# Decay and removal gates of a recurrent round made one round earlier, squared-key sum in the other side bank

## The diff under test

- The decay and removal gates of pair `k + 2` are made at the end of round `k`, between `project(k, 14)` and `project(k, 15)`, ahead of the output gate of pair `k - 1`. Those of pair 0 are made ahead of the rounds.
- ScalarE loads the sigmoid's table ahead of `keep_solution(k)`, and squares the keys and applies the sigmoids of pair `k + 2` as the last work of round `k`.
- The head sum of the squared keys goes to bank 1. The value flip, also in bank 1, comes after `next_inverse(k, 1)`.
- In bank 0 the turn of the output gate comes behind that of the decay gate.

```diff
-            return [(name, k + ahead) for k in range(-1, NHP + 1) for name, ahead in uses
+            return [(name, k + ahead) for k in range(-2, NHP + 1) for name, ahead in uses
                     if 0 <= k + ahead < NHP]
-        SIDE = {0: [("w", 1), ("kk", 1), ("b_tr", 0), ("akv", 0), ("bonus", 1), ("var", -1),
-                    ("first", 1), ("bsc", 1), ("ksc", 1), ("g", -1)],
-                1: [("a", 1), ("v_tr", 0), ("a_tr", 0), ("akv", 0), ("k_tr", 0), ("first", 1), ("bsc", 1), ("ksc", 1)]}
+        SIDE = {0: [("b_tr", 0), ("akv", 0), ("bonus", 1), ("var", -1),
+                    ("first", 1), ("bsc", 1), ("ksc", 1), ("w", 2), ("g", -1)],
+                1: [("kk", 1), ("v_tr", 0), ("a_tr", 0), ("akv", 0), ("k_tr", 0), ("first", 1), ("bsc", 1), ("ksc", 1),
+                    ("a", 2)]}
...
             def key_norm_ready(hp):
-                fill(0, "kk", hp)
+                fill(1, "kk", hp)
                 pe.wait_ge(s["kk_sq"], hp + 1)
...
# TensorE (sum_piece and head_sum now take the bank: 1 for the squared keys, 0 else)
+            gates(0)
             for k in range(-1, NHP + 1):
                 here, after, before = 0 <= k < NHP, k + 1 < NHP, k >= 1
                 if after:
-                    gates(k + 1)
-                if after:
                     key_norm_ready(k + 1)
...
                 if here:
+                    next_inverse(k, 1)
                     value_flip(k)
-                    next_inverse(k, 1)
...
                 project(k, 14)
+                if k + 2 < NHP:
+                    gates(k + 2)
+                    project(k, 15)
                 if before:
                     output_gate(k - 1)
-                project(k, 15)
+                if k + 2 >= NHP:
+                    project(k, 15)
...
# ScalarE
+            key_squares(0)
+            gates(0)
             for k in range(-1, NHP + 1):
-                if after:
-                    key_squares(k + 1)
-                    gates(k + 1)
...
                 if here:
+                    keep_inverse(k, 1)
                     keep_value(k)
-                    keep_inverse(k, 1)
...
+                if k + 2 < NHP:
+                    nc.scalar.preload_act_table_set("sigmoid_and_others")
                 if here:
                     keep_solution(k)
                     keep_transitions(k)
                     keep_readout(k)
+                if k + 2 < NHP:
+                    key_squares(k + 2)
+                    gates(k + 2)
...
# VectorE
             def key_norm(hp):
                 dve.wait_ge(s["kk_ps"], hp + 1)
-                free(TS(f(O_RN), banks[0][:, :], 1e-24, None, ALU.max), 0)
+                free(TS(f(O_RN), banks[1][:, :], 1e-24, None, ALU.max), 1)
```

More of the change, by code:

```diff
@@ L668, in variance_ready, with head_sum, sum_piece @@
                 pe.wait_ge(s["y_sq"], hp + 1)
-            def head_sum(off, done):
-                mm(banks[0][:, :], con(C_HEAD), f(off)).then_inc(s[done], 1)
-            def sum_piece(off, done, q, h):
+            def head_sum(b, off, done):
+                mm(banks[b][:, :], con(C_HEAD), f(off)).then_inc(s[done], 1)
+            def sum_piece(b, off, done, q, h):
                 at = (2 * q + h) * CH
                 for e in range(2):
-                    last = mm(banks[0][CH * e:CH * (e + 1), at:at + CH], half(O_CON + C_HEAD + e * CH, e), half(off + at, e))
+                    last = mm(banks[b][CH * e:CH * (e + 1), at:at + CH], half(O_CON + C_HEAD + e * CH, e), half(off + at, e))
                 if (q, h) == (NT - 1, 1):
@@ L910, in _ @@
                 if after:
-                    gates(k + 1)
-                if after:
                     key_norm_ready(k + 1)
                 if here:
-                    off_diagonal(k, 1, (lambda q, h: sum_piece(O_Q1, "kk_ps", q, h)) if after else None)
+                    off_diagonal(k, 1, (lambda q, h: sum_piece(1, O_Q1, "kk_ps", q, h)) if after else None)
                 elif after:
-                    head_sum(O_Q1, "kk_ps")
+                    head_sum(1, O_Q1, "kk_ps")
                 if before:
@@ L953, in _ @@
                 if here:
-                    off_diagonal(k, 4, (lambda q, h: sum_piece(O_Q1, "bonus_ps", q, h)) if after else None)
+                    off_diagonal(k, 4, (lambda q, h: sum_piece(0, O_Q1, "bonus_ps", q, h)) if after else None)
                 elif after:
-                    head_sum(O_Q1, "bonus_ps")
+                    head_sum(0, O_Q1, "bonus_ps")
                 if before:
@@ L965, in _ @@
                 if here:
-                    off_diagonal(k, 5, (lambda q, h: sum_piece(O_Y, "var_ps", q, h)) if before else None)
+                    off_diagonal(k, 5, (lambda q, h: sum_piece(0, O_Y, "var_ps", q, h)) if before else None)
                 elif before:
-                    head_sum(O_Y, "var_ps")
+                    head_sum(0, O_Y, "var_ps")
                 project(k, 8)
@@ L1285, in key_norm @@
             def key_norm(hp):
-                side_read(act, 0, "kk", hp)
+                side_read(act, 1, "kk", hp)
                 A(f(O_RN), f(O_RN), ACT.Ln, scale=65536.0).then_inc(s["kk_ln"], 1)
```

## The program it belongs to

```python
w = -jax.nn.softplus(-(w0 + jnp.tanh(xw @ w1) @ w2)) - 0.5
decay = jnp.exp(-jnp.exp(w.astype(jnp.float32)))
a = jax.nn.sigmoid(a0 + (xa @ a1) @ a2)
g = jax.nn.sigmoid(xg @ g1) @ g2
kk = heads(k * k_k)
kk = kk * lax.rsqrt(jnp.maximum(jnp.sum(kk * kk, axis=-1, keepdims=True), 1e-24))
k = k * (1.0 + (a - 1.0) * k_a)
y = rwkv7_scan(rh, decay.reshape(B, S, H, N), kh, vh, -kk, kk * ah)
# rwkv7_scan, one step:
#   sa = state @ a_t
#   state = state * w_t + sa * b_t^T + v_t k_t^T ;  y_t = state @ r_t
...
out = ((y + bonus.reshape(B, S, D)) * g).astype(h.dtype) @ w_o
```

## Where the time went without the edit

| | |
|---|---|
| time, median of 3 runs | 1908.83 us (1908.17 to 1909.96) |
| profiled execution: own time, span | 1911.89 us, 1910.1 us |
| TensorE busy, whole span | 1822.3 us (95%) |
| stretch of the rounds, 115 to 538 us | 423.00 us |
| in it: TensorE busy, granted clock | 378.70 us, 0.95 |
| in it: VectorE, ScalarE, GpSimd busy | 206.27, 152.52, 128.26 us |

### Profiler output for the unedited kernel

How to read it: one execution, slowest core, us unless ns; L and a number is a source line. 1 busy time by engine, 2 the same in 40 slices (tenths; PEclk the granted TensorE clock), 3 DMA queues, 4 the chain that set the end, 5 groups by cost and what they waited for, 6 DMA issues and landing times.

```text
span 1910.1 us, 36221 instructions
## 1 busy us (share of the span) xinstructions
PE 1822.3 (95%) x15618; PEld 1382.3 (72%) x15618; DVE 916.8 (48%) x1561; ACT 771.9 (40%) x1310; POOL 194.0 (10%) x172
## 2 busy tenths in 40 slices
PE   8988999988999999999999999999999799999999
PEld 3745655555558888888887777777777688888887
DVE  6624555555444444433454654654654454444322
ACT  4333444443233222222456655655665532222211
POOL 0022333333000000000011111111111000000000
PEclk9988999998999999999999999999999899999999
DMA  3271011102013332333322222222222123333322
GB/s 115 84 249 47 28 31 30 31 28 83 28 55 111 94 98 95 100 99 100 99 78 78 78 67 80 81 63 87 78 67 67 45 90 100 98 100 100 99 93 95
DMA packets 57542, 155.01 MB, mean 81 GB/s; under 512 B 5591, under 2 KB 22535, under 8 KB 57384
## 3 DMA queue, kind: packets, MB, share of 16 engines
q1 hardware_dynamic: 57288, 152.63, 25.4%
q10 hardware_dynamic: 96, 0.07, 0.0%
HBM read 150.51 MB, written 11.61 MB: 85 GB/s over the span
## 4 chain that ended last, share of the span: by engine, by line
PE 67%; ACT 4%; issue 1%; DVE 1%; ACTq 0%; DVEq 0%
PE bank L520 65%; PE bank L523 2%; ACT f L1500 2%; ACT f L1513 1%; ACT f L1487 0%; ACT r L1478 0%; ACT f L1474 0%; DVE r L1861 0%; ACT f L1505 0%; DVE f L1584 0%; ACT r L1194 0%; DVE r L1573 0%; DVE f L1989 0%; ACT L1454 0%; DVE r L2006 0%
## 5 line engine op out<-in xcount | busy, mean ns | idle before, releaser
L520 PE MATMUL bank<-r 128*128 128x512 f32 x5424 | 1262.0, 392 | 6.9 <-DVE r L2006 3.7
L520 PEld LDWEIGHTS bank<-r 128*128 128x128 f32 x5424 | 1013.3, 188 | 234.6 <-issue 19.8
L520 PE MATMUL bank<-f 64*64 64x64 f32 (+5 forms) x9762 | 522.5, 260 | 56.9 <-ACT f L1266 15.6
L520 PEld LDWEIGHTS bank<-f 64*64 64x64 f32 (+3 forms) x9762 | 320.8, 144 | 245.9 <-issue 125.3
L1573 DVE TENSOR_TENSOR r<-f,r 128x1024 fp32r<-128x1024 f32 x222 | 273.2, 1231 | 385.3 <-ACT r L1194 385.3
L1194 ACT ACTIVATE r<-f 128x1024 fp32r<-128x1024 f32 x222 | 232.5, 1048 | 158.4 <-PE bank L520 141.2
L2158 POOL TENSOR_TENSOR r<-f,r 128x512 fp32r<-128x512 f32 x48 | 62.2, 1297 | 862.2 <-ACT r L1478 862.2
L1457 ACT ACTIVATE r<-f 128x512 fp32r<-128x512 f32 x44 | 27.8, 632 | 215.6 <-DVE f L1900 215.6
L1930 DVE TENSOR_TENSOR f<-bank,f 128x512 f32<-128x512 f32 x72 | 56.0, 778 | 87.7 <-PE bank L520 84.4
L1704 DVE TENSOR_TENSOR f<-bank,f 64x512 f32<-64x512 f32 x80 | 55.1, 689 | 65.7 <-PE bank L520 64.4
L523 PE MATMUL bank<-f 128*128 128x128 f32 x432 | 64.8, 280 | 20.8 <-ACT f L1513 14.2
(11 more groups left out here) (106 smaller groups left out, 927.8 us busy)
## 6 DMA issues: line engine op xcount, KB each, us to landing
f<-stream SPq DMA_DIRECT2D x245, 512.0 KB, 3.5
bias_copies<-bias_rows SPq DMA_DIRECT2D x3, 3072.0 KB, 24.4
f<-xT SPq DMA_DIRECT2D x16, 256.0 KB, 4.7
f<-lora_out SPq DMA_DIRECT2D x16, 128.0 KB, 3.8
f<-bias_copies SPq DMA_DIRECT2D x16, 128.0 KB, 3.2
f<-bias_copies SPq DMA_DIRECT2D x32, 64.0 KB, 3.0
outT<-f SPq DMA_DIRECT2D x8, 256.0 KB, 4.2
f<-wo_last SPq DMA_DIRECT2D x2, 512.0 KB, 6.0
```

Of the source, the lines that this page charges most:

```text
L520: return nc.tensor.matmul(out, lhsT, rhs, start=start, stop=stop, skip_group_check=True)
```

## On the chip

The edit saved 0.57% of the run time.

The kernel after took 1898.98 us (median of 5 runs, 1892.41 to 1899.66), the one before 1908.83 us. The ratio is 0.9943, 95% interval 0.9926 to 0.996: 10.9 us less, between 7.6 and 14.1; the two medians are 9.9 us apart. Four of the five executions took 1898.66 to 1899.66 us at a mean granted clock of 0.987 to 0.988, one took 1892.41 us at 0.993. The profiled execution has a span of 1897.3 us, 12.8 us less. TensorE's busy time is 1818.9 us (before 1822.3); most of the gain is idle time, and some is work at a higher clock.

A forecast was written before the change was run, and what follows sets the result against it. The prediction took TensorE to set the time, busy for 378.70 of the rounds' 423.00 us. Six turns at 2.1 us, 12.6 us less with small terms cancelling, gave 1896.5 us, between 1890 and 1903.

The forecast's parts named there:

- The direction: Whole kernel: faster, with a chance of 0.83; within 0.2% 0.12; slower 0.05.
- the wait ahead of the squared-key sum: TensorE's wait for ScalarE's table load and decay gate read, 2.10 us a turn, leaves the turns to rounds 0 to 6.
- the table load would cost nothing: Ahead of ScalarE's solution copies, where ScalarE sat idle for 2.65 us, the 1.28 us load should be free.
- with the small terms cancelling: Turns between rounds: new waits (about 0.5 us for score masks, up to 0.7 us for output gate) offset by 0.88 us saved.
- six turns at 2.1 us: The main gain, from the removed wait in the turns between rounds: 12.6 us in all.
- a wait of 0.88 us ahead of the gates: TensorE's wait in a turn between rounds, expected to go and set against the small new waits.
- The first turn: Expected to give nothing, since the stream's DMA stops TensorE for 5.73 us just behind it.
- the predicted 12.3 us: Whole kernel: the gain with the forecast time of 1896.5 us, against 1908.83 us measured before; the prediction's sum is 12.6 us.

## Afterwards

### Why the prediction was right, and where its sum was not

**The main cause.** The gain comes from the load of the sigmoid's table leaving the turn between rounds. In the kernel before, TensorE stood still for 2.10 to 2.13 us in each of seven turns: it had written the gates, and the next product in the same PSUM bank had to wait until ScalarE had loaded the table (1.28 us) and read the gate. With the load alone moved ahead of the solution copies, and all else as before, that wait was 0.85 us and the kernel took 1894.63 us, 0.994 of the time of before (0.9926 to 0.9954). With everything of the change but that move it took 1906.01 us, 0.9995 (0.9987 to 1.0004). With both, the change as timed, it took 1898.98 us, 0.9943 (0.9926 to 0.996). Making the gates a round early, with the bank and the order that this needs, adds nothing that these runs can tell.

**The direction and the wait were right.** The prediction said that the wait ahead of the squared-key sum would go, and the trace after has none of over 0.5 us in the turns to rounds 2 to 5. It said that the table load would cost nothing in ScalarE's idle time ahead of the solution copies. In the round that it read (round 5) ScalarE still idles 1.12 us behind the load before those copies. In rounds 1 to 4 the load (1.28 us) is 0.15 us longer than the idle time was (1.13 us), and this does not reach TensorE: its 402 products around those copies took 13.90 us in an undisturbed round before, and 13.90 after. The Trainium skill, "ScalarE: Activation LUTs", section "What ACT_TABLE_LOAD costs", gives about 1283 ns for the load and another 1380 ns of drain for a switch. The trace agrees on the load (1.28 us) and shows no second term beside it: in round 3 of the kernel after the load begins 0.02 us behind an activation, and the next activation begins 0.01 us behind the load. Moving it shortened the wait from 2.13 to 0.85 us, by the load and no more.

**The step that failed is "with the small terms cancelling".** The prediction took six turns at 2.1 us and let the new waits cancel. They do not: at full clock a round, from one removal flip (a transpose on TensorE) to the next, fell from about 46.7 to 45.63 us, by 1.06. Half of the 2.13 us is given back, in two terms:

- The gates now wait 0.44 us in each turn to rounds 0 to 5 until VectorE has read both score masks. The prediction named this and set it against a wait of 0.88 us ahead of the gates, which exists only in the turn to round 6, where no projection step covers the output gate's read. There the gates wait 1.49 us instead of 0.80, and the output gate 0.82.
- The value flip (TensorE's transpose of the values) now stands behind the first inverse step. The prediction did not speak of this at all. Before, the flip was work for TensorE while VectorE masked the inverse's input; now TensorE waits 0.21 us there, and the pieces run less densely. Moved alone, it made a full-clock round 47.40 us instead of 46.7, and the kernel slower by a ratio of 1.0013 (1.0004 to 1.0022), which is less than eight rounds of 0.7 us make; why stays open. In the last full round, which has no gates in either kernel, the change loses 0.80 us (43.65 to 44.45 us).

The four turns to rounds 2 to 5 at 1.06 us, 1.03 us in the turn to round 6 and 0.80 us lost in the last round make 4.5 us. The turn to round 1 has no output gate, so that the squared-key sum still waits 0.34 us for ScalarE. With the load alone moved this turn took 12.68 us at full clock, so that before it would have taken an estimated 12.68 + 1.28 = 13.96; after the change it took 13.50, another 0.5 us. In all the waits are worth some 5 us. The first turn, where the prediction expected nothing, is shorter by 1.08 us (30.29 to 29.21 us from the first projections to the removal flip), but TensorE stops in it for the stream's DMA in both kernels (5.73 and 5.60 us), and the same stretch took 29.51 us in a kernel that left this turn as it was. So no gain is shown there.

**What the sum left out is the clock.** Behind the 2.13 us wait TensorE's granted clock was at 0.5, the 1.2 GHz level, in four of the turns to rounds 1 to 5 of the profiled execution of before, and the three whole rounds among them took 48.15 to 48.56 us instead of 46.7. After the change it was full in all five. From the removal flip of round 0 to that of round 7 the profiled executions differ by 11.1 us (332.14 and 321.08): some 5 us of waits and four falls of some 1.6 us, less 0.3 because one round of the change ran 0.7 us slow and one of before 0.4. The spans differ by 12.8; of the other 1.7 us, 1.1 lie in the first turn and 1.2 ahead of it, less 0.6 behind the rounds. The Trainium skill, "TensorE: Matmul & The Clock Gate", section "HAM oscillation — how this bites in real kernels", tells of a kernel that starts cold behind a longer DMA wait, at every turn of its loop. Here the fall came behind waits of 2.13 us, and in four of five turns.

In the timed runs the clock is worth less: with the wait filled by useless products, which kept the clock full in the turns to rounds 1 to 5 and took no work away, the kernel ran at 0.9992 (0.9984 to 1.0001), 1.5 us less and at most 3.1. Waits of some 5 us and a clock of 1.5 to 3 us make 6.5 to 8, at the low end of the measured 7.6 to 14.1; what makes up the rest of the 10.9 stays open. So it was partly luck that the predicted 12.3 us (its own sum has 12.6) came near the measured 10.9: a term more than twice too large stood for one that was missing.

**The bank had to move.** With the squared-key sum put back into bank 0 the kernel took 1902.27 us, 0.9976 (0.9967 to 0.9984): the sum then waits 0.84 us in a turn for VectorE to read the output gate. It is a price of early gates and no gain by itself.

### What to carry to other kernels

When an engine waits for another, split the wait into what the other does in it, and move the piece that depends on nothing first: here a table load, two lines, gave all that a reordering of three engines gave (ratios of 0.994 and 0.9943). When a step moves in an in-order list, price what it used to cover where it stood, as well as what it covers in its new place. Take from the length of a removed wait the next wait behind it; look for that one (here 0.44 us for the score masks) in the same stretch of the trace.

### What was not expected of the hardware

TensorE's granted clock fell behind short waits, and not every time. Turns to rounds 1 to 5, one profiled execution of each kernel:

| kernel | longest wait in such a turn | turns with the clock at 0.5 behind it |
|---|---|---|
| before | 2.13 us | 4 of 5 |
| value flip moved alone | 2.13 us | 2 of 5 |
| change with the table load back in the turn | 1.62 us | 1 of 5, behind 1.05 us |
| table load moved alone | 0.85 us | 0 of 5 |
| change with the sum in bank 0 | 0.84 us | 0 of 5 |
| change | 0.44 us | 0 of 5 |
| wait filled with useless products | 0.42 us | 0 of 5 |

The same wait of 2.13 us was followed by half the clock in one turn and by the full clock in another of the same execution. In the turn to round 6, which has several waits of 1 us and more ahead of it (1.49, 1.00 and 1.47 us in the kernel before), the clock was at 0.5 in all seven. A single profile is therefore a poor measure of what such falls cost: the profiled before lost 6.4 us to them in these turns (four times 1.6), the timed comparison found 1.5, and at most 3.1.
